# A decoder layer on eight cores: gate C's weights move among the memory values, branch V and gate A go by turns, and two token masks are spread by TensorE

### What does this kernel compute?

```
h = rmsnorm(x, g_norm)
a_u, a_v, a_z, b_q, b_k, b_v, b_gd, b_z, c_q, c_z, gl = split_proj(h, w_in)
vn  = layernorm(gelu(a_v));  out_a = gelu(a_u) * spatial_mix(vn, w_s, b_s) * silu(a_z)
o   = gla_chunked(q, k, v, g);  out_b = rmsnorm(o, gn_g) * silu(b_z)
mk, mv = mem_kv(mem);  out_c = cross_attn(c_q, mk, mv) * silu(c_z)
gates = sigmoid(gl + b_gate)                       # three gates of 1024
x  = x + sum_i(gates_i * (out_i @ w_branch_i)) @ w_out;  y = rmsnorm(x, g_final)
```

### What was edited?

The order list is now written out: AU comes two chunks at a time in the first two turns of the memory values, GC two at a time in the last two; AV goes by turns with GA (AV, AV, GA, twice), and GA's other two chunks follow. JOINED and the hooks that need AV, AU or GC move to fitting units; for AV's layer norm these are now GA's units 2, 3 and 4 instead of 0, 1 and 2. The masks are loaded by SP as one row on one partition, ahead of the first weights; TensorE multiplies a column of ones with the row into banks 4 and 5 right after its warm-up products, and ScalarE copies the result to `turn` before its first split of weights.

```
+def in_turn(*names, times=4):
+    return [name for _ in range(times) for name in names]
+
+ORDER = (in_turn("K", times=2) + in_turn("Q", times=2) + in_turn("BZ") + in_turn("CQ") + in_turn("CZ") + in_turn("V")
+         + in_turn("GB", "AZ", "MK") + in_turn("MV", "AU", "AU", "PB", times=2) + in_turn("MV", "GC", "GC", "PB", times=2)
+         + in_turn("AV", "AV", "GA", times=2) + in_turn("GA", times=2) + in_turn("PC") + in_turn("PA") + in_turn("OUT"))
+CHUNKS = [(name, ORDER[:place].count(name)) for place, name in enumerate(ORDER)]
...
-ROW_SUMMED = ("CZ", "AZ", "AU", "AV", "GC", "PC")
+ROW_SUMMED = ("CZ", "AZ", "AU", "GC", "AV", "PC")
-JOINED = {("V", 1): "CZ", ("MK", 6): "AZ", ("PB", 7): "AU", ("GC", 7): "AV", ("GA", 0): "GC", ("PA", 4): "PC"}
+JOINED = {("V", 1): "CZ", ("MK", 6): "AZ", ("MV", 4): "AU", ("AV", 0): "GC", ("GA", 2): "AV", ("PA", 4): "PC"}
...
             sp.dma_start(prm[:, :], prm_in).then_inc(sem("prm_loaded"), 16)
+            sp.dma_start(turn[0:1, :], turn_in).then_inc(sem("turn_loaded"), 16)
             load(0)
...
-            pool.dma_start(turn, turn_in.broadcast_to([P, 2 * T])).then_inc(sem("turn_loaded"), 16)
...
-                if name == "GC" and n == 7:
+                if name == "GA" and n == 2:
                     act.wait_ge(rows_joined, ROW_SUMMED.index("AV") + 1)
                     A(avs, ps[:, AV_ROW, 0:QW], ACT.Gelu_apprx_tanh, scale=smp_r).then_inc(sem("avs_read"), 1)
...
-                if name == "GA" and n == 0:
+                if name == "AV" and n == 1:
                     sample_out("GC", sbz, ACT.Sigmoid)
-                if name == "GA" and n == 1:
+                if name == "GA" and n == 3:
                     act.wait_ge(sem("ln_stats"), 1)
                     A(ln_inv, mean_var[:, 1:2], ACT.Sqrt, bias=eps).then_inc(sem("ln_root"), 1)
...
-                if name == "AV" and n == 0:
+                if name == "MV" and n == 5:
                     sample_out("AU", gu, ACT.Gelu_apprx_tanh)
...
             act.wait_ge(sem("prm_loaded"), 16)
+            act.wait_ge(sem("turn_spread"), 1)
+            A(turn, over_partitions(4), ACT.Copy).then_inc(sem("turn_ready"), 1)
             hi(0)
...
+            def spread(row, b, done):
+                for half in range(2):
+                    ins = MM(ps[:, b + half, :], ones[0:1, 0:P], row[:, half * HALF:(half + 1) * HALF], start=True, stop=True)
+                ins.then_inc(sem(done), 1)
...
             for _ in range(16):
                 MM(ps[:, 0, 0:P], ones[:, 0:P], ones[:, 0:P], start=True, stop=True)
+            pe.wait_ge(sem("turn_loaded"), 16)
+            spread(turn[0:1, :], 4, "turn_spread")
             for name, n in UNITS:
+                if (name, n) == ("K", 2):
+                    pe.wait_ge(sem("turn_ready"), 1)
...
-                    if name == "GC":
+                    if name == "GA":
                         pe.wait_ge(sem("branch_ready"), 2)
                     row_joined(JOINED[name, n])
...
-                        dve.wait_ge(sem("turn_loaded"), 16)
+                        dve.wait_ge(sem("turn_ready"), 1)
...
-                if name == "GA" and n == 0:
+                if name == "GA" and n == 2:
                     for a in range(2):
                         dve.wait_ge(sem("av_read"), a + 1)
...
-                if name == "GA" and n == 1:
+                if name == "GA" and n == 3:
                     dve.wait_ge(sem("ln_root"), 1)
...
-                if name == "GA" and n == 2:
+                if name == "GA" and n == 4:
                     V.scalar_tensor_tensor(out=av, in0=av, scalar=ln_inv, in1=lnb, op0=ALU.mult, op1=ALU.add).then_inc(sem("vn_ready"), 1)
```

More of the change, by code:

```diff
@@ L65 @@
     BLOCKS[_name] = 4
-GROUPS = [("K",), ("Q",), ("BZ",), ("CQ",), ("CZ",), ("V",), ("GB", "AZ", "MK"), ("MV", "AU", "PB"), ("AV", "GC"), ("GA",),
-          ("PC",), ("PA",), ("OUT",)]
 CHUNK = 2048
 UNIT = CHUNK // 2
-CHUNKS = [(name, c) for names in GROUPS for c in range(BLOCKS[names[0]]) for name in names]
+def in_turn(*names, times=4):
[4 more added lines that the diff above has]
+CHUNKS = [(name, ORDER[:place].count(name)) for place, name in enumerate(ORDER)]
 UNITS = [(name, 2 * c + i) for name, c in CHUNKS for i in range(2)]
@@ L282, in read_out, with over_partitions @@
             eng.wait_ge(pair_free[PAIR[name]], BEFORE[name] + 2)
+        def over_partitions(b):
+            return ps[:, b:b + 2, :].rearrange("p b c -> p (b c)")
         w_loaded = [sem(f"w_loaded{i}") for i in range(RAW_SLOTS)]
```

### What does the profiler show before the change?

The page is one execution under the profiler, slowest core; times in us unless marked ns, Lnnn a source line. Parts: engine busy times, 40 slices in busy tenths (PEclk is TensorE's granted clock), DMA queues, the critical chain, the costliest instruction groups (busy, mean ns, idle before and its releaser), DMA issues.

```text
span 290.4 us, 6441 instructions; the slowest of 8 cores (284.7 to 290.4 us)
## 1 busy us (share of the span) xinstructions
PE 274.6 (95%) x2835; PEld 166.4 (57%) x2835; DVE 158.8 (55%) x221; ACT 98.7 (34%) x158; POOL 37.8 (13%) x68
## 2 busy tenths in 40 slices
PE   8199999999989999999999999999999999997993
PEld 7199988434645456475774865565543334444451
DVE  0486802449553553667467642178079974694313
ACT  2568032787300028550534430460501043310122
POOL 0387003003200050102000000100043000000000
PEclk9869999999999999999999999999999999999998
DMA  5999999999999989997999997649999999999901
GB/s 144 292 343 305 291 325 326 209 354 329 340 326 309 313 291 316 331 322 230 311 308 329 314 364 263 239 135 295 329 340 273 346 341 340 329 330 316 341 29 37
DMA packets 20212, 84.26 MB, mean 290 GB/s; under 512 B 2333, under 2 KB 2341, under 8 KB 17624
## 3 DMA queue, kind: packets, MB, share of 16 engines
q1 hardware_dynamic: 17256, 73.57, 78.4%
q0 software_dynamic: 2848, 10.15, 11.8%
q10 hardware_dynamic: 80, 0.13, 0.1%
HBM read 82.72 MB, written 1.12 MB: 289 GB/s over the span
## 4 chain that ended last, share of the span: by engine, by line
PE 78%; DVE 8%; DMA 8%; ACT 3%; issue 2%; SPq 0%; DVEq 0%
PE ps L698 26%; PE ps L686 25%; PE ps L706 14%; PE ps L1045 6%; DMA raw<-in_w_OUT 4%; DMA ra<-in_xt 3%; DVE ra L1248 2%; DVE ra L1308 2%; PE ps L984 1%; PE ps L1030 1%; DVE ra L1327 1%; ACT ra L464 1%; PE ps L961 1%; ACT ra L472 1%; PE ps L1064 1%
## 5 line engine op out<-in xcount | busy, mean ns | idle before, releaser
L698 PE MATMUL ps<-raw,xo 128*32 128x512 f32 (+1 forms) x576 | 70.0, 572 | 0.0
L1218 DVE TENSOR_TENSOR w_lo<-raw,w_hi 128x1024 fp32r<-128x1024 f32 x20 | 24.7, 1241 | 30.2 <-ACT w_hi L432 30.2
L1248 DVE SCALAR_TENSOR_TENSOR ra<-raw,xs,ra 128x1024 f32<-128x1024 f32 x28 | 35.9, 1281 | 1.7
L698 PE MATMUL ps<-raw,turned 128*32 128x256 f32 (+1 forms) x384 | 31.9, 451 | 2.3 <-DMA raw<-in_w_PA 1.7
L706 PE MATMUL ps<-raw,xs 128*32 128x256 f32 (+1 forms) x384 | 28.7, 361 | 0.0
L698 PEld LDWEIGHTS ps<-raw,xo 128*32 128x32 f32 x576 | 16.8, 109 | 20.1 <-issue 14.8
L432 ACT ACTIVATE w_hi<-raw 128x1024 fp32r<-128x1024 f32 x20 | 20.5, 1057 | 20.5 <-DMA raw<-in_w_K 8.4
L686 PE MATMUL ps<-xg_lo,w_hi 128*128 128x258 f32 x64 | 19.4, 304 | 6.4 <-DVE xg_lo L1252 6.4
L706 PEld LDWEIGHTS ps<-raw,xs 128*32 128x32 f32 x384 | 13.0, 110 | 20.2 <-issue 18.6
L698 PEld LDWEIGHTS ps<-raw,turned 128*32 128x32 f32 x384 | 12.0, 110 | 15.6 <-issue 8.0
L1045 PE MATMUL ps<-ra 128*128 128x320 f32 x64 | 18.8, 442 | 0.8 <-DVE ra L1349 0.8
(11 more groups left out here) (281 smaller groups left out, 430.6 us busy)
## 6 DMA issues: line engine op xcount, KB each, us to landing
raw<-in_w_BZ SPq DMA_DIRECT2D x4, 1024.0 KB, 35.2
raw<-in_w_CQ SPq DMA_DIRECT2D x4, 1024.0 KB, 14.9
raw<-in_w_CZ SPq DMA_DIRECT2D x4, 1024.0 KB, 14.7
raw<-in_w_V SPq DMA_DIRECT2D x4, 1024.0 KB, 23.3
raw<-in_w_GB SPq DMA_DIRECT2D x4, 1024.0 KB, 9.5
raw<-in_w_AZ SPq DMA_DIRECT2D x4, 1024.0 KB, 8.2
raw<-in_w_MK SPq DMA_DIRECT2D x4, 1024.0 KB, 7.7
raw<-in_w_MV SPq DMA_DIRECT2D x4, 1024.0 KB, 13.2
```

Source lines behind the costliest of these rows:

```text
L698: ins = MM(ps[r0:r0 + REP, b, cols], left[half][:, part * REP:(part + 1) * REP], right[half], start=start, stop=stop, skip_group_check=True)
L1218: V.tensor_tensor(w_lo[:, n % UNIT_SLOTS, :], src, f32(w_hi[:, n % UNIT_SLOTS, :]), ALU.subtract).then_inc(lo_done, 1)
L1248: V.scalar_tensor_tensor(out=sums, in0=w, scalar=x, in1=sums, op0=ALU.mult, op1=ALU.add).then_inc(row_summed, 1)
```

### How fast was the old version?

| | |
|---|---|
| median of 3 runs | 293.28 us (292.97 to 293.64) |
| the profiled execution | 292.22 us, span of its slowest core (5) 290.4 us |
| spans of the eight cores | 284.7 to 290.4 us |
| busy, core 5 | PE 95%, PEld 57%, DVE 55%, ACT 34%, POOL 13% |
| DMA | 84.26 MB, mean 290 GB/s |
| chain that ended last | PE 78%, DVE 8%, DMA 8%, ACT 3%, issue 2% |

### What happened to the run time?

Run time went down by 0.63%.

The changed kernel took 291.79 us (median of the 9 runs of the first measurement) against 293.28 us; the ratio is 0.9937, with a 95% interval from 0.9912 to 0.9962. So the change helps, by 0.1 to 0.9 per cent; the two intervals barely overlap.

The account below looks back on a forecast made before the run. The prediction took TensorE to bound the kernel until about 250 us and the weight stream from there. Its terms, -2.66 + 0.40 + 0.10 + 0.47 = -1.69, took 293.28 to 291.6 us, range 290.2 to 293.5.

Parts of the forecast that it names:

- The weights stream through the old hole, and the late loads at the end go (-2.66): New order fills the 180 to 200 us hole, ending late-weight waits on PA and OUT: -2.66 us, bounds 0 and -2.66.
- The estimate of 7.7 us: PA's loads, issue to landing: MK's median of 7.7 us taken, against 9.7 allowed for the last one.
- the whole of it goes: At the end, all 2.66 us by which core 5 exceeded core 6 from mix to last sum would vanish.
- Rival 4: The hole only moves, as VectorE's row sums free slots singly; half of 2.66 comes back, 292.9 us, chance 0.08.
- The values' product behind GC (+0.40): TensorE waits as GC's Sigmoid precedes ScalarE's copy of the turned probabilities: +0.40 us, bounds 0 and 0.8.
- The layer norm chain (+0.10): AV's layer norm has less TensorE work beside it, a dead heat at the variance: +0.10 us, bounds 0 and 1.4.
- Rival 2: Layer norm chain becomes the new wait, a table load falling into its path: 1.3 us more, 292.9, chance 0.10.
- The start (+0.47): SP's extra issue for the masks' row delays x and the first product: +0.47 us, bounds 0 and 0.9.
- a sign of being wrong: At the start, a first product over 1 us later would show the prediction wrong.
- covered by x: ScalarE's masks copy, 1 to 1.3 us, delays the first split, needed only beside x, which lands later on core 5.
- The masks' bytes (0): Dropping POOL's 512 KB broadcast frees 1.6 us of stream where full slots later hold it: no gain.
- rival 3: The clock stays up at the start: 2.75 us, half of 5.5, saved, 288.9 us, chance 0.08.

Follow-up runs that it names:

- second profile: Profile from measuring the unaltered changed kernel once more beside its variants: ratio 0.9975 to the kernel before, 290.98 us against 291.34.
- masks_alone_2: Kernel before, with its old chunk order, given only the masks loaded as a row and spread: ratio 1.0046, 292.63 us against 291.34.
- copy_later_2: Changed kernel with ScalarE's copy of the spread masks moved behind its first splits of weights and x: ratio 0.9925, 289.46 us.

### Why the prediction came out right, and where its steps did not

1. **The weights stream through the old hole, and the late loads at the end go (-2.66): the mechanism is right, the size depends on the execution.** The order alone gives the gain, the end's loss falls below 0.5 us on six of eight cores in the first profile and vanishes on all eight in the second. One link was different: PA's loads do not leave sooner, they land sooner behind their issue. The estimate of 7.7 us for that was near on cores 2 to 7 (6.55 to 7.76) and too short on cores 0 and 1 (9.62 and 10.62). And the step "the whole of it goes" took the slowest core's wait for a constant. The first profile's slowest core gained 34.55 - 33.80 = 0.75 us there, the second's 2.92 against the same row; and on the chip of the second the old order with the masks' edit lost only 0.4 to 2.4 us at the end, which fits the smaller gain measured there. In the second profile the lead of the last PA load on core 1 is 264.7 - 261.9 = 2.8 us; loads that land 3.7 us later after their issue, as in the first, spend it. Rival 4, that the hole only moves, did not happen: in neither profile of the changed kernel has any core 20 us with a DMA share under 0.88 between 140 and 260 us.
2. **The values' product behind GC (+0.40): right.** 0.45 us late on core 1; 0.48 come back when the copy goes first.
3. **The layer norm chain (+0.10): right.** 0.13 us late at the variance, no wait elsewhere in it. Rival 2 did not happen.
4. **The start (+0.47): the wrong step, and a number that luck brought near.** Core 5's first product moved from 13.44 to 13.97, and the latest of the eight from 13.93 to 14.24. But the mean of the eight moved from 12.41 to 13.46 and, in the second profile, 13.69: over 1 us, which the prediction had named as a sign of being wrong. SP's issue, which was charged, costs nothing that can be seen, and ScalarE's copy with its wait for the spread, which was counted as covered by x, costs 1.3 us in the mean. The cover was taken from core 5, where x was late and VectorE idled for 1.42 us; half of the cores had no such idle time. And the prediction left out that VectorE's low part of the weights stands between the split and the low part of x: the first split starts 1.65 us later in the mean (8.32 to 9.97), more than core 5's 1.42 would have covered. The time is set by the slowest core, which had been late already: by K's last product the slowest core has moved by -0.28 us in the first profile (now it is core 1) and +0.24 in the second, the mean by 1.3 and 1.1.
5. **The masks' bytes (0): right, as far as can be seen.** `masks_alone_2` is slower, not faster, and its end lies within the spread of the kernel before.
6. **What was not in the sum:** the late code, 0 to 1.3 us in the first profile, 0.44 on its slowest core. Apart from it, K's last product and the mix are 172.42 + 39.44 = 211.86 us apart, against 166.6 + 44.53 = 211.13 before: +0.73, for which points 2 and 3 predicted 0.50 and measured 0.48 + 0.13 = 0.61; the last 0.1 us lies in no single wait.
7. **The clock at the start: stayed low, as the sum had it.** The stretch from 13.97 to 20.10 us shows 0.50, after an idle time of 4.60 us instead of 6.44, so rival 3 did not happen. It had fallen at 9.9 us, half a microsecond behind the two added products, which ran from 7.39 to 9.37. In `copy_later_2`, where the first product comes earlier, core 2 idles for only 2.34 us ahead of it, and its products start at 0.50 as well. How long the clock stays there differs by core, from 3.4 to 5.9 us after the first product before and from 2.8 to 6.2 in the two profiles after, and K takes 24.3 to 25.7 us from first to last product accordingly; the sum had no term for that. The Trainium skill (TensorE: Matmul & The Clock Gate, "What's actually happening") says that the throttled clock is the default and that activity releases it. By that rule the two added products could have kept the clock up; the 0.50 says that they did not.

For the two profiles the terms add up like this. First: K's last product on the slowest core 38.98 to 38.70 (-0.28), to the mix +0.73 and +0.44 of late code, the end -0.75: +0.14, and the span went from 290.4 to 290.6. Second, core 0: +0.24, +0.71, -2.92: -1.97, and the span is 288.4 where it was 290.4. The forecast of -1.69 lies between them. But the second sum sets an execution of the one set beside the profile of the other; in its own set, where the kernel before ran at 291.34 us and not at 293.28, the change brought 0.36 us. So that the forecast met the first median (-1.49) so closely owes something to the set, and to the execution, that it was read from.

### What carries over to other kernels?

A wait that comes from a stream being level with the engine is no constant of the kernel: read it on all cores and price it as a range between them, as the cores' own spread from 31.89 to 34.55 us would have told here. Before an added instruction is called covered, look at each core for what covers it; cover by a late transfer is gone wherever that transfer is early. And put a convenience (here a copy that nobody needs for 50 us) behind the work that starts the kernel, not ahead of it: with two lines moved, the masks' edit costs nothing that can be seen.

### What was unexpected in the hardware?

A stall of TensorE of 2.0 to 2.6 us was followed on three cores by a stretch at 1.2 GHz (a mean of 0.51 over 6.55 us on core 1), while stalls of 2.5 to 3.0 us on three others were not; so a late load can cost more than its wait. TensorE stood still for up to 1.6 us inside a group of matmuls, and the longer, the later a 16 KB block of its instructions was fetched. And POOL's small pieces held the DMA engines 1.4 times as long per byte as the weights did.
